# Eight places instead of six for the expert weights of a mixture, with the expert loop written out

**Trace summary.** One profiled execution on the slowest core, in us unless ns is written; L12 is line 12 of the kernel. 1 busy time (PEld: TensorE's weight loads), 2 busy tenths in 40 slices (PEclk: granted clock), 3 DMA queues, 4 the chain that ended last, 5 costly groups with the idle time before them and its releaser, 6 DMA issues.

```text
span 2423.5 us, 26405 instructions
## 1 busy us (share of the span) xinstructions
PE 2291.7 (95%) x10504; PEld 1403.0 (58%) x10504; DVE 1006.0 (42%) x2156; ACT 345.5 (14%) x705; POOL 54.4 (2%) x98
## 2 busy tenths in 40 slices
PE   6999999999999999999999999999899999999987
PEld 5888698458887884476554333333397533444443
DVE  5265656758666567124642111111245621111112
ACT  2221111001221110011531111111100111111111
POOL 0100000002000000000000000000000000000000
PEclk9999999999999999999999999999999999999999
DMA  9745968856468688521067999999944479999996
GB/s 319 260 167 197 331 241 302 317 180 226 162 238 310 241 300 292 204 101 53 35 248 296 429 429 428 428 429 428 412 175 166 150 296 428 429 429 428 428 428 287
DMA packets 163270, 705.81 MB, mean 291 GB/s; under 512 B 7281, under 2 KB 16753, under 8 KB 137585
## 3 DMA queue, kind: packets, MB, share of 16 engines
q1 hardware_dynamic: 158512, 691.49, 72.3%
q0 software_dynamic: 4672, 13.14, 1.6%
HBM read 699.33 MB, written 5.28 MB: 291 GB/s over the span
## 4 chain that ended last, share of the span: by engine, by line
PE 73%; DMA 20%; DVE 3%; ACT 2%; issue 1%; SPq 1%; DVEq 0%; ACTq 0%
PE banks L613 71%; DMA ring<-in_exp_w_down_dram 20%; DMA ring<-in_w_ada_dram 1%; DVE acc L1781 0%; ACT UT L1415 0%; PE banks L675 0%; DVE acc L1754 0%; ACT arena L1606 0%; SPq L2579 0%; DVE arena L2187 0%; DVE arena L2194 0%; DVE X L1857 0%; PE banks L1164 0%; PE banks L1002 0%; SPq L2655 0%
## 5 line engine op out<-in xcount | busy, mean ns | idle before, releaser
L613 PE MATMUL banks<-ring,arena 128*64 128x512 f32 (+2 forms) x3776 | 974.6, 591 | 76.1 <-DVE arena L2194 29.2
L613 PEld LDWEIGHTS banks<-ring,arena 128*64 128x64 f32 (+1 forms) x3776 | 396.9, 147 | 617.2 <-issue 548.8
L613 PE MATMUL banks<-UT,ring 128*128 128x256 f32 (+1 forms) x3696 | 727.0, 356 | 8.5 <-ACT UT L1415 3.9
L613 PEld LDWEIGHTS banks<-UT,ring 128*128 128x128 f32 x3696 | 622.4, 192 | 86.5 <-issue 13.3
L1781 DVE SCALAR_TENSOR_TENSOR acc<-ring,cact,acc 128x512 f32<-128x512 f32 x280 | 212.7, 760 | 9.9
L2186 DVE TENSOR_TENSOR arena<-arena,banks 128x512 f32<-128x512 f32 x32 | 34.0, 1061 | 438.5 <-PE banks L613 438.5
L1579 ACT ACTIVATE arena<-banks 128x512 f32<-128x512 f32 (+1 forms) x96 | 65.2, 679 | 795.6 <-PE banks L613 756.4
L613 PE MATMUL banks<-arena 64*128 64x512 f32 (+4 forms) x752 | 120.1, 430 | 3.7 <-ACT arena L1450 2.0
L2194 DVE TENSOR_TENSOR arena<-banks,acc 128x512 f32<-128x512 f32 x32 | 22.1, 692 | 208.6 <-PE banks L613 208.6
L613 PEld LDWEIGHTS banks<-arena 64*128 64x128 f32 (+2 forms) x752 | 59.5, 171 | 69.3 <-issue 55.6
L613 PE MATMUL banks<-ring,XN 128*128 128x512 f32 (+1 forms) x192 | 73.1, 540 | 2.8 <-DVE XN L1951 2.8
(11 more groups left out here) (252 smaller groups left out, 1465.8 us busy)
## 6 DMA issues: line engine op xcount, KB each, us to landing
ring<-in_exp_w_gate_dram SPq DMA_DIRECT2D x64, 2048.0 KB, 22.0
ring<-in_exp_w_up_dram SPq DMA_DIRECT2D x64, 2048.0 KB, 25.1
ring<-in_exp_w_down_dram SPq DMA_DIRECT2D x64, 2048.0 KB, 17.1
ring<-in_w_in_dram SPq DMA_DIRECT2D x26, 2048.0 KB, 14.3
ring<-in_mod_w_dram SPq DMA_DIRECT2D x24, 2048.0 KB, 9.0
ring<-in_w_ada_dram SPq DMA_DIRECT2D x20, 2048.0 KB, 7.9
ring<-in_w_up_dram SPq DMA_DIRECT2D x16, 2048.0 KB, 9.3
ring<-in_w_down_dram SPq DMA_DIRECT2D x16, 2048.0 KB, 9.4
```

What stands on the lines that cost most here:

```text
L613: return nc.tensor.matmul(o, lhs, rhs, start=start, stop=stop)
```

**Starting point.**

| | before |
|---|---|
| time, median of 3 (lowest to highest) | 2425.65 us (2425.36 to 2426.35) |
| the profiled execution's own time, its span | 2425.39 us, 2423.5 us |
| granted TensorE clock, mean | 0.994 |
| busy: TensorE matmul, VectorE, ScalarE | 2291.7 us (95%), 1006.0 us (42%), 345.5 us (14%) |
| chain that ended last | PE 73%, DMA 20%, DVE 3%, ACT 2% |
| moved by all queues | 705.81 MB, mean 291 GB/s |
| instruction queues q8 and q14 | 0.97 MB and 0.21 MB |
| mixture loop of L = 2, of L = 3 | about 1286 to 1745 us, about 1952 to 2410 us |

**Reference program.**

```python
D_MODEL = 1024; SEQ = 256; N_EXPERTS = 16; TOP_K = 2; EXPERT_FF = 1024

def moe_ffn(h, router_w, router_bias, w_gate, w_up, w_down):
    hf = h.reshape(t_count, d)
    scores = jax.nn.softmax((hf @ router_w).astype(jnp.float32), axis=-1)
    ...
    _, local = lax.top_k(in_group, TOP_K)
    e_idx = grp[:, None] * EXPERTS_PER_GROUP + local
    wts = jnp.take_along_axis(scores, e_idx, axis=-1)
    wts = wts / wts.sum(-1, keepdims=True)
    ...
    def expert_block(args):
        xb, e = args
        return (jax.nn.silu(xb @ w_gate[e]) * (xb @ w_up[e])) @ w_down[e]
    ...
    out = jnp.zeros((t_count + 1, d), hf.dtype).at[slot_tok].add(ys * slot_w[:, None].astype(ys.dtype))
```

**Patch.** In `grouped` the 96 pieces of a layer go round eight places (`WIDE`) instead of six: the six slots of the ring, one in the working arena (`spare`), and one (`odd`) made of four buffers that are idle in this stage. Pieces 6 and 7 (the first two of expert 1) are issued once the second output projection piece of the layer (`wo`) has been read, ahead of the loop. Piece i then waits for piece i - 8 to be read. The loops over experts on TensorE and SyncE are written out for `grouped`; VectorE and ScalarE keep theirs. `XG` and `G` move to another place of the arena. In `dense` the loop is split after `TURNS` = 12 experts, since the counts of the semaphores differ.

```diff
+WIDE = SLOTS + 2
+TURNS = NE * 6 // WIDE
...
-        XG = view(0, 512)
-        G = view(512, 512)
+        XG = view(9706, 512)
+        G = view(10218, 512)
+        spare = view(0, 4, D)
+        odd = XN[:, :, :], view(4608, D), trig[:, :, :].rearrange("p a n -> p (a n)"), acc[:, 1, :]
...
-                def slot(s, more):
+                def in_ring(s):
+                    return ring[:, s, :].rearrange("p (k n) -> p k n", n=D)
+
+                def slot(k, e):
+                    turn, s = divmod(6 * e + k, WIDE)
+                    if s == SLOTS:
+                        pe.wait_ge(m["spare_full"][0], 16 * (turn + 1))
+                        return spare
+                    if s > SLOTS:
+                        pe.wait_ge(m["spare_full"][1], 64 * (turn + 1))
+                        return None
                     _, use = place[("moe", L, s)]
-                    pe.wait_ge(slot_full[s], 16 * use + more)
-                    return ring[:, s, :].rearrange("p (k n) -> p k n", n=D)
+                    pe.wait_ge(slot_full[s], 16 * (use + turn))
+                    return in_ring(s)
+
+                def half_row(w, kk, h):
+                    cols = slice(h * 512, h * 512 + 512)
+                    if w is not None:
+                        return w[:, kk, cols]
+                    if kk == 3:
+                        return odd[2 + h]
+                    return odd[0][:, kk, cols] if kk < 2 else odd[1][:, cols]
...
-                    with pe.Fori(0, NE) as e:
+                    for e in range(NE):
...
-            def load_expert(L, k, e):
-                dst = ring[:, k, :].rearrange("p (a k n) -> p a k n", a=1, n=D)
-                sp.dma_start(dst, expert(L, k)[:, bass.ds(e, 1)]).then_inc(slot_full[k], 16)
+            def load_spare(L, k, e, i):
+                src, sm = expert(L, k)[:, e], moe[L]["spare_full"][i]
+                if i == 0:
+                    sp.dma_start(spare, src).then_inc(sm, 16)
+                    return
+                sp.dma_start(odd[0], src[:, 0:2]).then_inc(sm, 16)
+                sp.dma_start(odd[1], src[:, 2]).then_inc(sm, 16)
+                for h in range(2):
+                    sp.dma_start(odd[2 + h], src[:, 3, h * 512:h * 512 + 512]).then_inc(sm, 16)
+
+            def spare_pieces(L):
+                sp.wait_ge(*released[("wo", L, 1)])
+                for k in range(2):
+                    load_spare(L, k, 1, k)
+
+            def read(L, i):
+                e, k = divmod(i, 6)
+                if readers[k] is None:
+                    return moe[L]["half_read"], 2 * e + 1 + k // 2
+                return moe[L]["g_full"][SPOT[readers[k]][0]], fillings(readers[k], e)
...
                 with sp.If(fits == 1):
-                    with sp.Fori(1, NE) as e:
-                        for k, name in enumerate(readers):
-
-                            if name is None:
-                                sp.wait_ge(m["half_read"], k // 2 - 1 + e * 2)
-                            else:
-                                b, i = SPOT[name]
-                                sp.wait_ge(m["g_full"][b], 1 + i - FILLS[b] + e * FILLS[b])
-                            load_expert(L, k, e)
+                    for i in range(WIDE, 6 * NE):
+                        e, k = divmod(i, 6)
+                        s = i % WIDE
+                        sp.wait_ge(*read(L, i - WIDE))
+                        if s >= SLOTS:
+                            load_spare(L, k, e, s - SLOTS)
+                        else:
+                            dst = ring[:, s, :].rearrange("p (k n) -> p k n", n=D)
+                            sp.dma_start(dst, expert(L, k)[:, e]).then_inc(slot_full[s], 16)
...
                     if j == SLOTS - 1:
+                        spare_pieces(l)
                         other_experts(l)
-                        for k, name in enumerate(readers):
-                            b = SPOT[name or "gate"][0]
-                            released[("moe", l, k)] = (moe[l]["half_read"], 2 * NE - 1 + k // 2) if name is None else \
-                                (moe[l]["g_full"][b], fillings(name, NE - 1))
+                        for k in range(SLOTS):
+                            released[("moe", l, k)] = read(l, 6 * NE - WIDE + k)
```

More of the change, by code:

```diff
@@ L244, in plan_pieces @@
             if key[0] == "moe" and key[2] == SLOTS - 1:
-                uses = [u + NE - 1 for u in uses]
+                uses = [u + TURNS - 1 for u in uses]
     return pieces, place
@@ L450, in build @@
                 d_evicted=[sem(f"dense_evicted{L}{b}") for b in range(BANKS)],
-                d_silu=sem(f"dense_silu{L}"), half_read=sem(f"first_half_read{L}"),
+                d_silu=sem(f"dense_silu{L}"), spare_full=[sem(f"spare_slot_full{L}{i}") for i in range(2)],
+                d_late=[sem(f"dense_late_full{L}{k}") for k in range(SLOTS)], half_read=sem(f"first_half_read{L}"),
                 onehot=sem(f"onehot_ready{L}"), scaled=sem(f"gather_scaled{L}"), pw=sem(f"scatter_weights_ready{L}"))
@@ L1039, in project @@
                         for kh in range(2):
-                            w = slot(first + kh, e * 16)
+                            w = slot(first + kh, e)
                             for kk in range(KC // 2):
@@ L1043, in project @@
                                 for h in range(2):
-                                    x = mm(bank[h * CAP:h * CAP + CAP, :], XE[:, kk, kh, :], w[:, kk, h * 512:h * 512 + 512],
+                                    x = mm(bank[h * CAP:h * CAP + CAP, :], XE[:, kk, kh, :], half_row(w, kk, h),
                                            k == 0, k == KC - 1)
@@ L1080, in grouped @@
                         evicted_until("hidden", evictions("hidden", e))
-                        w = [slot(4 + h, e * 16) for h in range(2)]
+                        w = [slot(4 + h, e) for h in range(2)]
                         bank = start("down", e)
@@ L1086, in grouped @@
                                     x = mm(bank[hf * CAP:hf * CAP + CAP, :], HS[:, j, h * CAP:h * CAP + CAP],
-                                           w[h][:, j, hf * 512:hf * 512 + 512], h + j == 0, h * 4 + j == 7)
+                                           half_row(w[h], j, hf), h + j == 0, h * 4 + j == 7)
                         done(x, "down")
@@ L1095, in dense, with dense_slot, expert_steps @@
                         mm(banks[:, n, :], SW[:, 0:P], YS, False, True)
-                    with pe.Fori(0, NE) as e:
-                        wg, wu, wd = ([slot(first + kh, e * 16) for kh in range(2)] for first in (0, 2, 4))
+                    def dense_slot(k, e, late):
+                        _, use = place[("moe", L, k)]
+                        if late:
+                            pe.wait_ge(m["d_late"][k], e * 16 - 16 * (TURNS - 1))
+                        else:
+                            pe.wait_ge(slot_full[k], 16 * use + e * 16)
+                        return in_ring(k)
+                    def expert_steps(e, late):
+                        wg, wu, wd = ([dense_slot(first + kh, e, late) for kh in range(2)] for first in (0, 2, 4))
                         for gi in range(8):
@@ L1117, in dense @@
                                 x.then_inc(m["d_full"][b], 1)
+                    with pe.Fori(0, TURNS) as e:
+                        expert_steps(e, False)
+                    with pe.Fori(TURNS, NE) as e:
+                        expert_steps(e, True)
                 fits = pe.value_load(flag[0:1, 0:1], min_val=0, max_val=1)
@@ L1586, in dense @@
                 def dense():
+                    act.wait_ge(m["spare_full"][1], 64)
                     with act.Fori(0, NE) as e:
@@ L2196, in dense @@
                 def dense():
+                    dve.wait_ge(m["spare_full"][0], 16)
                     V.memset(ACC, 0.0).then_inc(m["pw"], 1)
@@ L2585, in other_experts, with load_pieces @@
                 with sp.If(fits == 1):
-                    with sp.Fori(1, NE) as e:
-                        for k, name in enumerate(readers):
-                            if name is None:
-                                sp.wait_ge(m["half_read"], k // 2 - 1 + e * 2)
-                            else:
-                                b, i = SPOT[name]
-                                sp.wait_ge(m["g_full"][b], 1 + i - FILLS[b] + e * FILLS[b])
-                            load_expert(L, k, e)
+                    for i in range(WIDE, 6 * NE):
[4 more added lines that the diff above has]
+                            load_spare(L, k, e, s - SLOTS)
+                        else:
+                            dst = ring[:, s, :].rearrange("p (k n) -> p k n", n=D)
+                            sp.dma_start(dst, expert(L, k)[:, e]).then_inc(slot_full[s], 16)
                 with sp.Else():
-                    with sp.Fori(1, NE) as e:
+                    def load_pieces(e, full):
                         for k in range(SLOTS):
@@ L2599, in other_experts @@
```

(7 more changed lines are left out.)

**Predicted.** The prediction took weight transfers at the link's ceiling to bound the later mixture loops: 9.8 us saved a layer, less 1.4 for the odd slot and 0.5 for instruction fetch, net 7.9, 15.8 in all, giving 2410 us, range 2404 to 2417.

**After the run.** The kernel needs nearly the same time, 0.34% less.

The kernel takes 2418.62 us (median of 8 executions, 2416.79 to 2421.23) against 2426.11 us before on the same chips (8 executions, 2425.03 to 2434.12). The ratio is 0.9966, 95% interval 0.9957 to 0.9975: faster by 7.5 us, about half of the forecast 15.8 us. The profiled execution took 2419.82 us, its span is 2418.0 us.

A forecast was written before the change was run, and what follows sets the result against it.

The forecast's parts named there:

- The loop is bound by the transfers: Mixture loops: weight transfers at the 428 GB/s ceiling set the pace; two pieces fewer inside save 2 x 4.895 = 9.8 us a layer.
- The two pieces fit into the idle time ahead of the loop: Just ahead of the mixture loops: stretches at 34 and 82 GB/s leave about 3.9 and 3.5 MB free for two pieces.
- TensorE's own time for 16 experts stays below that of the loop: Mixture loops: TensorE's floor of 16 x 27.24 = 436 us stays below the new loop time, about 450 us.
- The odd place, filled by four transfers, costs 1.4 us a layer: Mixture loops: 0.52 MB in 2 KB rows costs about 0.13 us more, eleven times, so 1.4 us a layer.
- Instruction fetch costs 0.5 us a layer: Mixture loops: written-out experts fetch instructions through a full link, an estimated 0.5 us a layer.
- Short fetch stalls are hidden: TensorE in the mixture loops: it waits for weights anyway, so short instruction fetch stalls are hidden; no separate size given.
- The strongest way to slower: Mixture loops: code fetch stalls TensorE over 3 us an expert; at 4 us, 2466 us in all. Slower had chance 0.05.

**Why the forecast was right in kind and wrong in size.**

The main cause of the outcome: weights are what the two mixture loops wait for, and the change moved two pieces of 2.1 MB a layer to a time ahead of the loop, when the DMA queue was nearly idle. With eight places against six, experts written out in both and all pieces whole, that took 460.1 - 450.6 = 9.5 us off each loop. More than half was given back in the same loops: 2.5 us a layer by fetching TensorE's written-out code (six places took 457.6 us with TensorE's code in a loop and 460.1 us written out), and 2.7 us a layer by filling one of the eight places in four parts (453.3 us, and 450.6 us with that place in one piece). The sum, -9.5 + 2.5 + 2.7 = -4.3 us a layer, is what the loops lost: 457.55 to 453.26 us. These three figures are steps of one path from the kernel before to the one after, so their sum is bound to agree. Other pairs of kernels bear each of them out: splitting a second place cost 2.4 us more (455.6 us); with eight whole places, TensorE's code in a loop of four experts took 2.0 us off (448.6 us); and with TensorE's code in a loop in both, six and eight places differ by 457.6 - 448.6 = 9.0 us.

Two terms of the forecast's sum failed, the cost of the odd place and that of the instruction fetch; the steps one by one:

- The loop is bound by the transfers, and the gain is the time of two pieces of 4.895 us: right, 9.5 us measured against 9.8. More places did not raise the rate; it stayed at 428 GB/s where all pieces were whole.
- The two pieces fit into the idle time ahead of the loop: right. The stretches that moved 34 and 82 GB/s now move 304 and 308.
- TensorE's own time for 16 experts stays below that of the loop: right. The fastest kernel measured (eight whole places, TensorE's code in a loop of four experts) has loops of 448.6 us, still above 16 x 27.24 = 436 us.
- The odd place, filled by four transfers, costs 1.4 us a layer: this term was mis-sized; it is 2.7 us. The forecast priced only the quarter in 2 KB rows and took the rest as free. The trace's packet records (size in bytes, mean ns of one, in 1985 to 2385 us, after the change) show that the other parts lose too:

```
 2048   86.8
 4096  161.9
 8192  314.2
16384  615.6
```

  A whole piece is one packet of 16 KB per partition, 616 ns. The odd place needs 314 + 162 + 2 x 87 = 650 ns, 34 ns more, in 8 partitions of a piece on each DMA engine (128 / 16); each of the three further completion writes has 9 ns. The records overlap a little: those of the 400 us add up to 6459 us, 59 more than 16 engines have, over 15995 packets, so by 3.7 ns a packet. Less that, it is 8 x (34 - 3 x 3.7) + 3 x (9 - 3.7) = 200 ns a piece and, for 11 pieces inside the loop, 2.2 us a layer. The kernels with none, one and two split places put it at 2.7 and 2.4 us (450.6, 453.3 and 455.6 us a loop). The 2 KB parts, all that the forecast priced, are 20 of the 34 ns (2 x 87 - 616 / 4). The Trainium skill, page "DMA: Bandwidth & Descriptors", section "Rules for kernel authors", advises to coalesce many small transfers into one large one; this case agrees, though the parts were 0.25 to 1 MB each.
- Instruction fetch costs 0.5 us a layer: this term was mis-sized; it is 2.0 to 2.5 us. The forecast worked the 0.5 out of no row, and no run shows it. An instruction packet of 16 KB takes 1060 ns where a packet of weights of the same size takes 615. It also slows the packet of weights behind it on the same engine, which took 1.08 to 1.16 us (packet records of the kernel with six places and the code written out, in its loops). So each fetch sets one engine back by about 1.06 + 1.10 - 0.61 = 1.55 us. Thirteen in 400 us are 20 us of one engine's time, 1.3 us of all sixteen; the weights moved in 400 us agree, 170.91 MB against 171.46 before, 0.55 MB or 1.3 us at 428 GB/s. The rest goes with the engines running apart: at the end of the L = 3 loop the 16 completion writes of the last piece came within 1.0 us before the change, and within 3.6 us with six places and the code written out (packet records). On average an engine was 1.0 and 2.3 us ahead of the landing. TensorE can start only when the slowest engine is done, so that is 1.3 us more, and 1.3 + 1.3 is about the 2.5 us measured. That the fetches hit some engines more often than others follows from the spread: in that loop it grew from 1.4 to 3.6 us, more than the 1.55 us of one fetch, while it stayed between 0.9 and 1.0 us before the change. No run steered them to one engine.

  The Trainium skill, page "DMA: Bandwidth & Descriptors", section "Why a DMA increments its semaphore by 16 and not by 1", says that the engines of one transfer finish independently and that only the full count means that the data is there; the spreads of 1.0 and 3.6 us agree. The Trainium skill, page "Runtime: NRT & Kernel Launch", section "Instruction fetch mechanics", calls the cost of crossing a 16 KiB block of code mostly hidden. It is hidden from TensorE's own pace here (27.1 us for an early expert, 27.24 before), but not from a loop that waits for the DMA engines.
- Short fetch stalls are hidden since TensorE waits for weights anyway: no run contradicts it, and it is beside the point. An early expert took no longer written out (27.10 us against 27.24); the fetches cost at the queue.
- The strongest way to slower, TensorE stalled by over 3 us an expert in fetching its code, did not come about: the loops became shorter.

**What to carry to other kernels.**

Where a loop waits for a link that is busy all the time, price every change by what it adds to the link's own work, packet by packet, and not by bytes or by the engine that looks busy: smaller packets, further completion writes and instruction fetches all count there. A buffer stitched together from leftovers is worth less than one that is contiguous; moving two small buffers to join the leftovers gave back 2.7 us a layer here. Writing out a loop on TensorE has a price even where TensorE itself waits, if the transfers that it waits for share the link with the code. Here a loop body of four experts sufficed for eight places, and took TensorE's fetches out after the first pass.

**What was not expected of the hardware.**

- A packet's time is close to a fixed part plus a part by size: 86.8, 161.9, 314.2 and 615.6 ns for 2, 4, 8 and 16 KB, so some 10 ns (2 x 86.8 - 161.9 = 11.7, 2 x 161.9 - 314.2 = 9.6, 2 x 314.2 - 615.6 = 12.8) for each packet beyond its bytes in these records, of which 3 to 4 ns overlap with the neighbouring packet. Rows of 2 KB are therefore not yet at the full rate: 386 GB/s in 1750 to 1760 us, where nearly all packets have 2 KB, against 428.
- A loop body of four experts of TensorE code was fetched once and then ran from what was loaded: q8 moved four packets of 16 KB in the first pass of the loop of L = 3 and none in the last three.
- An instruction packet and the packet of weights behind it on the same engine took about 1.06 and 1.10 us, together 2.2 us for 32 KB, where two packets of weights take 1.2 us.
- The DMA engines stay within 1.0 us of each other over a loop of 457 us when only weights run through them, and drift to 3.6 us with 13 instruction packets in 400 us among them. Nothing in the loop brought them together again: with TensorE's code in a loop of four experts, where the fetches ended after the first pass, the engines were 2.4 us apart at 2048 us and 2.5 us apart at 2385 us.
